# Router logits from rows that are not yet normalised, tile 0's router steps between weight blocks, and the output bias products in the second expert's round

### Which function is being tuned?

```
x = x + g1 * merge_branches(...) # ends with y @ w_out, 1024 x 1024
h = rms_norm(x, norm2) * (1 + sc2) + sh2
logits = h @ w_router + b_router # 32 experts
top_v, top_i = top_k(logits, 4)
comb = one_hot(top_i) weighted with softmax(top_v)
for e in range(32):
    a = h @ w1[e] + b1[e] # 1024 x 2048
    gate = min(a[:, :1024], 7); up = clip(a[:, 1024:], -7, 7)
    out += comb[:, e] * ((gate * sigmoid(1.702 * gate) * (up + 1)) @ w2[e] + b2[e])
x = x + g2 * out
```

### What does the change do?

The raw rows `u2 = x1 * gain` are transposed and multiplied with the router's weights; the root factor of the norm (`rstd2`) multiplies the logits behind the product, and the one-hot matrices, so that a gather brings normalised rows. The shift's part of the logits is a product of its own, made once (`shT`, `shift`), and its part of the gathered rows is added as ScalarE reads them, now in eight pieces. `yT` is made by tile of tokens. Tile 0's `uT`, `logits` and `rank` stand within and between the weight blocks of `out`; tile 0's part of the first gather is done before tile 1's steps. `combT` is no longer in the list: its work is done within the first expert's blocks, and the bias products come in the second expert's round.

```
-    plan += [(("yT", j), "dve") for j in range(4)]
-    plan += [(("out", 0, 2), "dve"), (("ada", 4), "act"), (("ada", 5), "act"), (("out", 1, 2), "dve")]
-    plan += [(("out", c, 3), "dve") for c in range(2)]
-    plan += [(("ada", j), "act") for j in (6, 7)]
-    for t in range(2):
-        plan += [(("h2T", t, j), "act") for j in range(2)] + [(("logits", t), "dve")]
-    plan += [(("rank",), "dve"), (("combT",), "dve")]
+    plan += [(("attn_o", 0, 2), "dve"), (("shT",), "act"), (("attn_o", 0, 3), "dve"), (("shift", 0), "dve")]
+    plan += [(("attn_o", 1, 2), "dve"), (("shift", 1), "dve"), (("yT", 0, 0), "dve"), (("yT", 1, 0), "dve")]
+    plan += [(("attn_o", 1, 3), "dve"), (("yT", 0, 1), "dve"), (("ada", 4), "act"), (("ada", 5), "act")]
+    plan += [(("out", 0, 2), "dve"), (("yT", 1, 1), "dve"), (("out", 1, 2), "dve")]
+    plan += [(("uT", 0, 0), "act"), (("uT", 0, 1), "act"), (("out", 0, 3), "dve"), (("logits", 0), "dve")]
+    plan += [(("uT", 1, 0), "act"), (("rank", 0), "dve"), (("out", 1, 3), "dve")]
+    plan += [(("uT", 1, 1), "act"), (("logits", 1), "dve"), (("ada", 6), "act"), (("rank", 1), "dve"), (("ada", 7), "act")]
...
+BETWEEN = {("out", 0, 3): [("uT", 0, 0), ("uT", 0, 1)], ("out", 1, 3): [("uT", 1, 0), ("rank", 0)]}
...
             def gather_read(e):
                 act.wait_ge(x_full, e + 1)
-                act.activation(xg[:].rearrange("p k c -> p (k c)"), banks[7][:], ACT.Copy).then_inc(xg_ready, 1)
+                for k in range(KB):
+                    act.activation(xg[:, k, :], banks[7][:, k * CAP:(k + 1) * CAP], ACT.Identity,
+                                   bias=shift2[:, k:k + 1]).then_inc(xg_ready, 1)
...
-            def second_norm(t):
-                dve.scalar_tensor_tensor(h2[:, t, :], h2[:, t, :], stat[:, 2 * t + 1:2 * t + 2], mod_row(1),
-                                         ALU.mult, ALU.add).then_inc(h2_ready, 1)
...
+                    dve.tensor_tensor(u2[:, t, cols], x1[:, t, cols], mod_row(2)[:, cols], ALU.mult).then_inc(u_ready, 1)
+                    if col:
+                        rsqrt(10 + 4 * t, 1, D, lambda: mean2(t))
...
-                    done(dve.tensor_tensor(lp[:, t, 0:E], bank_of(name)[:, 0:E], br_b[:], ALU.add))
+                    done(dve.scalar_tensor_tensor(lp[:, t, 0:E], bank_of(name)[:, 0:E], rstd2(t), router_b[:],
+                                                  ALU.mult, ALU.add))
...
+                    dve.tensor_scalar(onehot[:, t, :], slot_no[:, 0:CAP], rank[:, t, 0:1], rstd2(t),
+                                      ALU.is_equal, ALU.mult).then_inc(onehot_ready, 1)
...
                 for k in range(KB):
+                    if k == 4:
+                        for other in between:
+                            router_tile(other)
...
+            def first_gather(t):
...
+                pe.wait_ge(onehot_ready, t + 1)
+                for k in range(KB):
+                    last = pe.matmul(banks[7][:, k * CAP:(k + 1) * CAP], u2[:, t, k * P:(k + 1) * P], onehot[:, t, :],
+                                     start=(t, k) == (0, 0), stop=t == 1, skip_group_check=True)
+                if t == 1:
+                    last.then_inc(x_full, 1)
...
                     else:
-                        was_read(pe, PLAN[max(n for n in range(len(PLAN)) if n % 8 == 7)][0])
-                    gather(e)
-                    if not begun:
+                        first_gather(1)
                         for reader_ in ("act", "dve"):
                             pe.wait_ge(read[reader_], sum(w == reader_ for _, w in PLAN))
-                        output_bias()
...
-                    pe.wait_ge(xg_ready, e + 1)
...
                     for k in range(KB):
+                        if k < 4:
+                            pe.wait_ge(xg_ready, KB * e + (k + 1 if k < 3 else KB))
                         in_block(u, k, p, j)
+                        if k == 3 and not begun:
+                            turn_comb()
+                        if k == 4 and u == 1 and is_at(p, FIRST_PASS):
+                            output_bias()
```

More of the change, by code:

```diff
@@ L527, in _ @@
                     sp.dma_start(b1_rows[:], b1[0]).then_inc(in_b1, 16)
[L529 to L534, removed]
+                if UNITS[n] == ("half", 2 * CHUNK_OF[("out", 0)] + 1):
+                    full(sp, ("ret_o", 1, 3))
+                    sp.dma_start(wr_sb[:], w_router[0].rearrange("(k p) e -> p k e", p=P)).then_inc(in_late, 16)
+                    sp.dma_start(norm2_b[:], norm2[0:1, :].broadcast_to([P, D])).then_inc(in_norm2, 16)
+                    sp.dma_start(slot_no[:], consts[:, C_SLOT:C_SLOT + P]).then_inc(in_late, 16)
+                    sp.dma_start(tri[:], consts[:, C_TRI:C_TRI + P]).then_inc(in_late, 16)
+                    sp.dma_start(br_b[:], b_router[0:1, :].broadcast_to([P, E])).then_inc(in_late, 16)
             def slot_free(m, p, j):
@@ L549, in slot_free @@
                 elif s == 15:
-                    full(sp, ("yT", 3))
+                    full(sp, ("yT", 1, 1))
                 elif s in (10, 11):
@@ L737, in _ @@
                     full(act, name)
[L738 to L741, removed]
+                    _, t, j = name
+                    act.activation(yH[:, 4 * j:4 * j + 4, t * P:(t + 1) * P],
+                                   bank_of(name)[:].rearrange("p (a b) -> p a b", b=P), ACT.Copy).then_inc(yH_ready, 1)
+                elif kind == "shT":
+                    full(act, name)
+                    done(act.activation(shift2[:], bank_of(name)[:, 0:KB], ACT.Copy))
+                elif kind == "uT":
                     full(act, name)
                     _, t, j = name
-                    done(act.activation(h2T[:, 4 * j:4 * j + 4, t * P:(t + 1) * P],
+                    done(act.activation(uT[:, 4 * j:4 * j + 4, t * P:(t + 1) * P],
                                         bank_of(name)[:].rearrange("p (a b) -> p a b", b=P), ACT.Copy))
@@ L778, in _, with weigh @@
                         act.activation(aH[:, 4 * j:4 * j + 4, :], oaT[:, 4 * j:4 * j + 4, :], ACT.Copy).then_inc(oH_ready, 1)
[L779 to L790, removed]
+                if kind == "out":
+                    c, t = name[1], name[2] - 2
+                    act.wait_ge(x1_ready, 2 * t + c + 1)
+                    act.wait_ge(squares, 4 + 2 * RH + 2 * t + c)
+                    act.activation(junk2[:], x1[:, t, c * CW:(c + 1) * CW], ACT.Square,
+                                   accum_out=stat[:, 8 + 4 * t + c:9 + 4 * t + c]).then_inc(squares, 1)
+                    if c:
+                        std(10 + 4 * t, 1)
+            def weigh(t):
+                act.wait_ge(neg_top, t + 1)
+                act.activation(comb[:, t, :], lp[:, t, 0:E], ACT.Exp, bias=route[:, t:t + 1]).then_inc(expl, 1)
             def gather_read(e):
                 act.wait_ge(x_full, e + 1)
-                act.activation(xg[:].rearrange("p k c -> p (k c)"), banks[7][:], ACT.Copy).then_inc(xg_ready, 1)
+                for k in range(KB):
+                    act.activation(xg[:, k, :], banks[7][:, k * CAP:(k + 1) * CAP], ACT.Identity,
+                                   bias=shift2[:, k:k + 1]).then_inc(xg_ready, 1)
             def round_act(u, p, j):
@@ L802, in round_act @@
                     gather_read(e)
+                    if is_at(p, FIRST_PASS):
+                        for t in range(2):
+                            weigh(t)
                 if u < E:
@@ L1078, in _ @@
                 elif kind == "yT":
[L1079 to L1082, removed]
+                    _, t, j = name
+                    dve.wait_ge(yH_ready, [("yT", 0, 0), ("yT", 1, 0), ("yT", 0, 1), ("yT", 1, 1)].index(name) + 1)
+                    where = (slice(None), slice(4 * j, 4 * j + 4), slice(t * P, (t + 1) * P))
+                    done(dve.tensor_tensor(yL[where], bank_of(name)[:].rearrange("p (a b) -> p a b", b=P),
+                                           yH[where].bitcast(f32), ALU.subtract))
+                elif name == ("shift", 0):
+                    full(dve, name)
+                    done(dve.tensor_tensor(diag[:], ident[0:E, 0:E], bank_of(name)[0:E, 0:1].broadcast_to([E, E]), ALU.mult))
+                elif name == ("shift", 1):
+                    dve.wait_ge(in_late, 64)
+                    full(dve, name)
+                    done(dve.tensor_tensor(router_b[:], bank_of(name)[:, 0:E], br_b[:], ALU.add))
                 elif kind == "out":
                     _, col, t = name
+                    t -= 2
                     cols = slice(col * CW, (col + 1) * CW)
-                    if (col, t) == (0, 2):
+                    if (col, t) == (0, 0):
                         was_read(dve, ("ada", 3))
@@ L1099, in _ @@
                     if t == 0:
-                        dve.wait_ge(in_late, 64)
-                        dve.wait_ge(h2_ready, 2)
+                        full(dve, ("shT",))
+                        was_read(dve, ("shift", 1))
```

(113 more changed lines are left out.)

78 lines of the change are left out of this document (35 added, 43 removed).

### What does the profiler show before the change?

One profiled execution on the slowest core, in us unless ns is written; L12 is line 12 of the kernel. 1 busy time (PEld: TensorE's weight loads), 2 busy tenths in 40 slices (PEclk: granted clock), 3 DMA queues, 4 the chain that ended last, 5 costly groups with the idle time before them and its releaser, 6 DMA issues.

```text
span 1499.2 us, 18380 instructions
## 1 busy us (share of the span) xinstructions
PE 1436.6 (96%) x6916; PEld 790.6 (53%) x6916; DVE 502.4 (34%) x1039; ACT 322.3 (21%) x492; POOL 61.4 (4%) x37
## 2 busy tenths in 40 slices
PE   4789999999999989999999999999999999999996
PEld 2677877887778773443444444443443433344332
DVE  2685434564577631121121121122122112111212
ACT  2654455344454320000000010010010000000000
POOL 0112030203000000000000000000000000000000
PEclk8899999999999969999999999999999999999999
DMA  9633113154668877999999999999999999999996
GB/s 368 227 113 112 57 57 112 56 197 157 219 251 295 341 284 301 422 420 421 422 423 421 422 422 422 421 422 422 422 422 421 422 422 421 422 422 422 421 422 273
DMA packets 91566, 491.77 MB, mean 328 GB/s; under 512 B 9408, under 2 KB 10048, under 8 KB 39264
## 3 DMA queue, kind: packets, MB, share of 16 engines
q1 hardware_dynamic: 91520, 491.15, 80.9%
HBM read 490.07 MB, written 1.05 MB: 328 GB/s over the span
## 4 chain that ended last, share of the span: by engine, by line
PE 71%; SPq 13%; DMA 8%; DVE 4%; ACT 2%; issue 2%; DVEq 0%; ACTq 0%
PE bank L1536 21%; SPq L562 12%; PE bank L1547 10%; PE bank L1321 7%; PE bank L1323 7%; PE bank L1322 7%; PE bank L1526 6%; DMA wx<-in_w_exp_in 5%; PE bank L1576 3%; DMA wx<-in_w_exp_out 2%; PE bank L1431 2%; PE bank L1558 2%; PE bank L1338 2%; DVE wl L835 1%; PE bank L1419 1%
## 5 line engine op out<-in xcount | busy, mean ns | idle before, releaser
L1536 PE MATMUL bank<-wx,xg 128*64 128x512 f32 x2048 | 472.5, 600 | 10.2 <-DMA wx<-in_w_exp_in 8.1
L1536 PEld LDWEIGHTS bank<-wx,xg 128*64 128x64 f32 x2048 | 137.4, 137 | 290.6 <-issue 256.7
L1547 PE MATMUL bank<-wx,act_t 128*64 128x512 f32 x1024 | 232.4, 596 | 1.1 <-DMA wx<-in_w_exp_out 1.1
L1321 PE MATMUL bank<-wh,hH 128*128 128x512 f32 x416 | 173.7, 418 | 6.5 <-DVE hL L902 4.0
L1323 PE MATMUL bank<-wh,hL 128*128 128x512 f32 x416 | 164.2, 395 | 0.0
L1322 PE MATMUL bank<-wl,hH 128*128 128x512 f32 x416 | 163.9, 394 | 0.0
L808 ACT ACTIVATE a_sb<-bank 128x512 f32<-128x512 f32 x32 | 19.1, 597 | 643.1 <-PE bank L1536 643.1
L1547 PEld LDWEIGHTS bank<-wx,act_t 128*64 128x64 f32 x1024 | 70.5, 137 | 133.7 <-issue 124.8
L1251 DVE COPY a_sb<-bank 128x512 f32<-128x512 f32 x32 | 22.1, 691 | 353.6 <-PE bank L1536 353.6
L835 DVE TENSOR_TENSOR wl<-raw,wh 128x2048 fp32r<-128x2048 f32 x54 | 123.0, 2314 | 48.4 <-ACT wh L592 48.3
L1526 PEld LDWEIGHTS bank<-onehot,h 128*128 128x128 f32 x1024 | 120.0, 196 | 25.4 <-issue 25.4
(11 more groups left out here) (214 smaller groups left out, 1135.2 us busy)
## 6 DMA issues: line engine op xcount, KB each, us to landing
wx<-in_w_exp_in SPq DMA_DIRECT2D x256, 1024.0 KB, 26.1
wx<-in_w_exp_out SPq DMA_DIRECT2D x128, 1024.0 KB, 26.2
raw<-in_w_in SPq DMA_DIRECT2D x38, 1024.0 KB, 7.4
raw<-in_w_ada SPq DMA_DIRECT2D x24, 1024.0 KB, 7.1
raw<-in_w_ret_o SPq DMA_DIRECT2D x8, 1024.0 KB, 8.6
raw<-in_w_attn_o SPq DMA_DIRECT2D x4, 1024.0 KB, 8.9
raw<-in_w_out SPq DMA_DIRECT2D x4, 1024.0 KB, 7.4
rows<-in_x SPq DMA_DIRECT2D x1, 1024.0 KB, 5.2
```

What stands on the lines that cost most here:

```text
L1321: pe.matmul(ps[:], hi, wh[wslot][:, kk, :], start=start, stop=False)
L1536: last = pe.matmul(banks[4 + c][half * HALF:(half + 1) * HALF, :], xg[:, k, :], wx[slot_of(m)][:, half * FF + c * CW:half * FF + (c + 1) * ...
L1547: last = pe.matmul(banks[6][half * HALF:(half + 1) * HALF, :], act_t[:, 2 * c + s, :], wx[slot_of(m)][:, s * D + half * CW:s * D + (half + ...
```

### How fast was the old version?

| | |
|---|---|
| time, median of 3 | 1499.72 us (1495.25 to 1500.5) |
| the profiled execution's own time | 1501.06 us |
| its span | 1499.2 us |
| TensorE busy | 1436.6 us (96%) |
| VectorE busy | 502.4 us (34%) |
| ScalarE busy | 322.3 us (21%) |
| DMA: read from HBM | 490.07 MB |
| 1 MB loads of expert weights | 256 of w_exp_in, 128 of w_exp_out |

### What happened to the run time?

The kernel now needs 0.85% less time.

The changed kernel takes 1485.04 us, the median of 13 runs (1483.42 to 1495.12), against 1499.72 us for the kernel before (13 runs, 1494.78 to 1504.5). The ratio is 0.9915, with a 95% interval of 0.9903 to 0.9927: faster by 12.7 us (10.9 to 14.5). The ratio goes by all runs of both kernels; the quotient of the two medians alone would be 0.9902, or 14.7 us. The two profiled executions, 1499.2 us and 1481.6 us long, lie 17.6 us apart. Further down, a cost or gain in microseconds for a timed run is its ratio less another's, times 1499.7 us; between two such kernels it is uncertain by about 3 us, and the range in brackets behind it says so.

A forecast was written before the change was run, and what follows sets the result against it. The prediction took the expert stage to be bound by the weight stream, router time counting only through its pause: 14 us less 4.7 us given back is 9.3 us gained, so 1490.4 us, range 1485 to 1497.

The forecast's parts named there:

- The pause: Weight stream stopping at 550 to 570 us with all 18 slots full: about 14 us, the most the change can give.
- what is given back: Bias products and weight turning where slots free hardly faster than they fill, perhaps half clock in first expert: 4 to 5 us.
- What bounds the kernel: Expert stage: bound by the weight stream at 422 GB/s; router time counts only as far as it pauses that stream.
- When TensorE gets to the first block: After the projection ends at some 537 us and some 11 us of router work: near 548 or 549 us, 15 to 16 us earlier.
- The strongest way to the other side: Half clock through first expert and bias products, late slots, new stream gaps eat the gain: about 1500 us; 0.32 within 0.5%.

### Why was the prediction right, and which sizes in it were off?

The prediction said 1490.4 us with a range from 1485 to 1497 us; 1485.04 us lies at its very edge. Direction and mechanism held, two sizes did not. The pause was taken some 4 us too small and what is given back some 4 us too large; both errors go the same way, and that the time still fell inside the range, by 0.04 us, is luck.

**What bounds the kernel: right.** The prediction held that the expert stage is bound by the stream of expert weights, and that router time counts only as far as it makes that stream pause. From 800 to 1450 us both kernels move 422 GB/s. Between 550 and 610 us the kernel before moves 294 GB/s and the changed one 418, which is 18.2 us and 0.6 us of a full stream; the difference of 17.6 us is the whole difference of the two profiled spans. This is the main cause of the gain: the weight stream no longer stands still for want of a free slot (the longest wait for one was 32.0 us and is 8.4 us), because TensorE starts on the first expert's blocks 19.0 us earlier and is through the second's first products 16.6 us earlier (first product with w2 at 589.5 instead of 606.1 us). Seven profiles bear it out, of the kernel before and of six kernels with parts of the change or with added matmuls: each one's excess over the changed kernel in missing bytes from 550 to 610 us, told as time, agrees within 2.4 us with its excess in span, counted from the projection's end.

**The size of the pause: too small.** It was read as 14 us from the DMA shares 0.48 and 0.09 of the windows 550 to 560 and 560 to 570 us, and called the most that the change could give. The profiled pair gave 17.6 us. By bytes those two windows alone lack 14.9 us; the larger part of the error is that the dips from 570 to 600 us, 3.4 us more, were left out. The window from 590 to 600 us, at a share of 0.95, moved only 334 GB/s. The Trainium skill, in Perfetto Trace Analysis, Identifying the Most-Contended Engine, says to judge DMA by bandwidth and not by occupancy, which is misleading over 16 engines. The trace agrees: the window from 550 to 610 us of the kernel before has a share of 0.75, a gap of 15 us, where the bytes say 18.2 us.

**When TensorE gets to the first block: right, 3 us late.** Forecast at 548 or 549 us, 15 to 16 us earlier than before, measured at 545.3 us, 19.0 us earlier (before: 564.3 us). The last product of the projection ended at 535.4 us and not at some 537 us, and 10.0 us of router work followed, where 11 were forecast.

**What is given back: mis-sized, an error as large as that of the pause.** The prediction took 4.7 us off because the bias products (and the turning of the weights) would stand where TensorE frees slots hardly faster than the stream fills them, and because the first expert's blocks might meet the half clock. In the trace both were nearly free: the products took 3.70 us at full clock, the stream dipped once, to 401 GB/s from 590 to 600 us, and it lacked 0.6 us in all. The half clock, 31 us long in the kernel before (538 to 568.7 us), does not occur between 500 and 620 us. Whether the bias products give something back where they now stand is left open: with them and nothing else moved in the kernel before, the first block started 6.0 us earlier and the first product with w2 only 2.7 us, and the timed gain was 1.3 us, not told from zero; but in the profiled execution, the fastest of ten, the span from the projection's end was 5.3 us shorter.

**What carries the gain.** No single part does.

- With tile 0's steps put back behind the projection the changed kernel was 11.1 us slower (8.0 to 14.2), the time of the kernel before. TensorE then waits 2.5 us for ScalarE's copies, and the granted clock is 0.50 from 537 to 554 us. With that wait and the smaller ones filled by matmuls nobody reads, the clock stayed full and 3.9 us came back (0.5 to 7.3). So part of the 11.1 us is the clock, and 7.2 us (4.4 to 10.0) are left at full clock: the steps and waits behind the projection, with what the added matmuls cost.
- With the bias products put back ahead of the first block it was 5.7 us slower (2.6 to 8.8). In that run, behind the wait of 1.9 us for the combination weights, the clock was half for 10 us. How much of the cost that is stays open: with the waits filled the clock was half for 3.4 us, and the kernel was still 7.0 us slower (4.2 to 9.9).
- The two losses add up to 16.8 us, 4.1 us more than the 12.7 us gained, just more than the uncertainty of 4.0 us. So the parts seem to overlap; either alone left a stretch of half clock in its trace.
- The rows left unnormalised, with the root factor on the logits, were not tried alone. They are what lets tile 0's transposes start without the factor; what they are worth apart from that stays open. So does the worth of the small tables' earlier load and of the gather in halves.

**Why the timed gain is smaller than the profiles'.** The ratio says 12.7 us, the medians 14.7 us, the profiled pair 17.6 us. The profiled execution of the changed kernel took 1483.46 us, next to the fastest of its 13, and that of the kernel before 1501.06 us, above its median. The 13 executions of the changed kernel range from 1483.4 us at a mean granted clock of 0.989 to 1495.1 us at 0.982: some still meet a half clock that the profiled one was spared. No trace shows where in them it falls.

**The strongest way to the other side.** The prediction named a half clock through the first expert that eats the gain, about 1500 us. It did not come in the profiled execution of this order; the slowest of the 13, 1495.1 us at the lowest clock, may have met something of the kind. And the kernel with tile 0's steps put back met half clock both in the router stage and in the second expert, and took the time of the kernel before within the measurement's uncertainty (ratio 0.9989, 0.9972 to 1.0006).

### What carries over to other kernels?

In a kernel bound by a prefetched stream, count the stream's missing bytes around a slow stage, and all its dips: that is about the most a faster stage can give. Then follow the slot releases through the first rounds behind it, not only the start of the first. Seven other kernels of this case (the one before, and ones with parts of the change or with added matmuls) were set against the changed one, everything counted from the end of the projection: the span followed the first product with w2 within 1.6 us and the first product with expert weights within 2.3 us. In four of the seven the product with w2 was nearer, in two the first product, so which of them sets the time is not settled. Waits of 1.9 to 2.5 us in a chain of small steps cost twice, once themselves and once by TensorE's clock behind them; work moved into such waits has to fit them, as matmuls that overran them took back what they gave.

### What did the runs show of the hardware that was not expected?

The half clock, once there, can outlast its cause by far. In the kernel before it came at 538 us, after a wait of 2.2 us, and stayed until 568.7 us, although TensorE had no wait at all in the last 17 us of it:

```profile
551.00:568.00 17.00, 17.00 (x48) 9.75 (x49) 0.59 (x3) 0.60 (x1) 0.00 (x0) 0.50 0.22 93
```

With its waits filled, the same kernel lost the full clock at 551 us, in the middle of a gather and 1.5 us after a wait of 0.7 us, and got it back at 568 us. The changed kernel, with waits of 0.4 to 0.6 us in its router steps and of 0.9 and 1.5 us between the first two experts, did not lose it between 500 and 620 us. With tile 0's steps put back behind the projection it fell once more for 3.4 us (591.7 to 595.1 us), inside the bias products, with no wait right ahead of it; with the bias products put ahead of the first expert and the waits there filled, it fell for 3.4 us as they ended (558.9 to 562.3 us), again with no wait ahead. The Trainium skill, in TensorE: Matmul & The Clock Gate, Part 1, says that idle time halves the clock and that steady work brings it back. Of the seven falls between 530 and 620 us in these eight profiles, four came within 3 us of a wait of 1.9 to 2.5 us, as the first part says; one came behind a wait of 0.7 us and two with no wait near. The full clock did come back each time while TensorE worked, after stretches of 3.4 to 31 us at half clock with TensorE busy for most of each.
